# Reordering and mixing the steps of a kernel's first stage, with the key weights' memory given to gathered rows in two parts

### What is the reference?

```python
h = rmsnorm(x, norm1_g)
z = h @ w_in          # q, k, v (512 each), conv a/gate (256 each), short conv b/c/x (256 each)
a = diff_attention(rmsnorm(q), rmsnorm(k), v, lam)     # 4 heads, two softmaxes each, causal
u = silu(group_layernorm(causal_conv31(cf_a * sigmoid(cf_gate)) + cf_dw_b))
c = sc_b * causal_conv3(sc_c * sc_x)
x = x + concat(rmsnorm(a) * (1 - lam_init), u, c) @ w_out
h = rmsnorm(x, norm2_g)
q = (h @ wq).reshape(tokens, 8 heads, 2, 128)
sub = einsum("thcd,hcnd->thcn", q, keys)               # 128 keys in each half
s, i = top_k(sub, 16); sel = top_k(s[0] + s[1] pairs, 16)   # 16 experts of 16,384 per head
act = gelu(u_tab[eid] . h)
x = x + sum(softmax(sel_s) * act * v_tab[eid])
```

### What does the change do?

The list of the first stage is written out step by step in another order, in which key and value steps of different tiles are mixed with the other steps. `conv_in` becomes two steps for each pair and the taps eight steps and not five. The job `value 5` goes to the narrow accumulator. The row buffers are dealt out so that gathers 2 and 3 lie over the key weights of steps 0 to 3 and gathers 4 and 5 over those of steps 4 to 7: the first two wait for half the steps of the last key tile (`key_half`), the other two for the last two key tiles. The last two rows and not three come in halves, and the warm-up matmuls ahead of the last rows are 6 and 6, not 6 and 14. The constants NORM_LAG, TURN_LAG, QUERY_FILLS and CHOICE_AT are set and used nowhere.

```diff
--- before.py
+++ after.py
@@ -65,12 +65,13 @@
 FIRST = 2
 DIAGS = 4
 
-TAP_STEPS = 5
-
-WIDE_PROJECTIONS = [("key", 1), ("value", 1), ("key", 7), ("value", 5)]
+TAP_STEPS = 8
+
+WIDE_PROJECTIONS = [("key", 1), ("value", 1), ("key", 7)]
 EIGHT = 8
-WARM_SLOTS = {PIECES * SLOTS - 4: 6, PIECES * SLOTS - 3: 14}
-SPLIT_ROWS = 3
+WARM_SLOTS = {PIECES * SLOTS - 4: 6, PIECES * SLOTS - 3: 6}
+SPLIT_ROWS = 2
+NORM_LAG, TURN_LAG, QUERY_FILLS, CHOICE_AT = 3, 4, 1, 2
 WARM_UP = 20
 FIRST_QUERY_SLOT, MIXER_SLOT = 3, 10
 
@@ -120,71 +121,61 @@
 VALUES_LAST = 5
 
 
+def some(*step, first=0, count):
+
+    return [step + (i,) for i in range(first, first + count)]
+
+
 def prologue():
 
...
-    steps += [("conv_in", 0), ("turn_k", 2), ("conv_in", 1), ("token_rms", 2), ("glu",), ("q",)]
...
-    steps += [("conv_in", 2), ("taps", 3), ("conv_in", 3), ("turn_k", 3), ("taps", 4), ("conv_in", 4)]
...
-    steps += [("query", 0, 0, b) for b in range(QUERY_STEPS)] + [("copy_query", 0, 0), ("key_norm", 5)] + fills[:1] + [("turn_query", 0, 0), ("copy_turned", 0, 0)] + fills[1:2]
-    steps += [("match", 0, 0), ("copy_match", 0, 0)]
...
-    steps += [("first_eight",), ("gathers", 0, FIRST), ("spread_h2", 0), ("turn_k", 5)]
...
-    steps += [("key_sums", 6), ("norm2", 0), ("key_norm", 6), ("turn_k", 6), ("gathers", FIRST, FIRST + 2), ("key_sums", 7), ("gathers", FIRST + 2, FIRST + RING // 2)]
...
+    return [
+        ("split_first", 0), *some("split_w", 0, count=2), ("split_first", 1), *some("split_w", 0, first=2, count=2), ("split_x", 1),
...
+        ("constants",), ("conv_in", 0, 0), ("conv_in", 0, 1), *some("value", 2, first=3, count=2), *some("key", 2, first=5, count=1),
...
+        ("conv_in", 3, 0), ("conv_in", 3, 1), *some("value", 3, first=7, count=1), *some("key", 4, count=1), ("turn_k", 3), ("taps", 6),
+        ("conv_in", 4, 0), ("conv_in", 4, 1), ("value_out", 3), ("taps", 7), ("ln_mean",), *some("key", 4, first=1, count=2), ("ln_var",),
...
+        *some("w_out", 0, first=3, count=3), ("copy_h2", 0), *some("w_out", 0, first=6, count=1), ("norm2_sum", 0),
+        *some("w_out", 0, first=7, count=1), ("norm2_squares", 0), *some("key", 5, first=5, count=2), ("turn_h2", 0), ("rms_sum", 0),
+        *some("query", 0, 0, count=2), ("split_x", 7), *some("query", 0, 0, first=2, count=2), *some("key", 5, first=7, count=1),
+        ("copy_query", 0, 0), ("key_sums", 5), ("turn_query", 0, 0), *some("key", 6, count=1), ("copy_turned", 0, 0),
+        *some("key", 6, first=1, count=2), ("match", 0, 0), ("copy_match", 0, 0), ("first_eight",), *some("key", 7, count=1),
+        ("gathers", 0, 2), *some("key", 6, first=3, count=3), *some("key", 7, first=1, count=3), ("key_norm", 5),
+        *some("key", 7, first=4, count=3), ("turn_k", 5), *some("choose", 0, 0, count=1), ("spread_h2", 0),
+        *some("key", 6, first=6, count=1), ("gathers", 2, 4), ("norm2", 0), *some("key", 6, first=7, count=1),
+        *some("key", 7, first=7, count=1), *some("value", 5, count=1), ("key_sums", 6), *some("value", 5, first=1, count=3), ("key_norm", 6),
+        ("gathers", 4, 6), *some("value", 5, first=4, count=2), ("key_sums", 7), *some("choose", 0, 0, first=1, count=1), ("value_out", 5),
...
+        ("value_out", 7), *some("value", 7, first=6, count=2), ("gathers", 6, 10), ("turn_k", 7),
+    ]
 
 
 PROLOGUE = prologue()
@@ -220,7 +211,7 @@
     count, jobs = {w: 0 for w in places}, {}
     for step in EVERY_STEP:
         name = step[0]
-        of_many = name in ("key", "value", "w_out", "query")
+        of_many = name in ("key", "value", "w_out", "query", "conv_in")
         if name not in kind or (of_many and step[-1] != 0):
             continue
         job = step[:-1] if of_many else step
@@ -270,7 +261,7 @@
     w_hi = mem.sb("w_hi", [P, 2, KT, DA], F32R)
     over = Memory(nc, at, mem.at)
     places = [over.sb(f"rows{i}", [P, 2 * D]) for i in range(RING)]
-    rows = places[0:2] + places[4:6] + places[2:8:4] + places[3:8:4]
+    rows = places[0:8:4] + places[1:8:4] + places[2:8:4] + places[3:8:4]
 
     at = mem.at
     w_out = mem.sb("w_out", [P, KT, D])
@@ -431,6 +422,7 @@
         x_mid_ready, rms2_squared, rms2_asked, rms2_root, h2_ready = (
             sem("x_mid_ready"), sem("rms2_squared"), sem("rms2_asked"), sem("rms2_root"), sem("h2_ready"))
         eight_ready, value_half = sem("eight_ready"), sem("value_half")
+        key_half = sem("key_half")
         seeded, exp_asked, exp_ready, expert_ready, topped = (
             sem("seeded"), sem("exp_asked"), sem("exp_ready"), sem("expert_ready"), sem("topped"))
         gathered = [sem(f"gathered{i}") for i in range(RING + FIRST)]
@@ -627,8 +619,10 @@
 
                     pool.wait_ge(*full("query", 0, 0))
                 if g == FIRST:
-
-                    pool.wait_ge(*full("key", TT - 1))
+                    pool.wait_ge(key_half, 1)
+                if g == FIRST + RING // 4:
+                    for n in (TT - 2, TT - 1):
+                        pool.wait_ge(*full("key", n))
                 if g == FIRST + RING // 2:
                     pool.wait_ge(value_half, 1)
                 if g == FIRST + RING * 3 // 4:
@@ -694,16 +688,17 @@
                 begin("own_root")
                 pe.matmul(place("own_root")[:, 0:COLS], ones[:], own_sum[:], start=True, stop=True).then_inc(fills("own_root"), 1)
 
-            def conv_in(j):
-                pe.wait_ge(own_ready, 1)
-                pe.wait_ge(w_conv_loaded[j], 16)
-                begin("conv_in", j)
+            def conv_in(j, i):
+                if i == 0:
+                    pe.wait_ge(own_ready, 1)
+                    pe.wait_ge(w_conv_loaded[j], 16)
+                    begin("conv_in", j)
                 first = CONV_FROM[j]
-                for i in range(2):
-                    for k in range(KT):
-                        last = pe.matmul(place("conv_in", j)[:, i * COLS + first:(i + 1) * COLS], w_conv[j % 2][:, k, i * P:(i + 1) * P],
-                                         own[:, k, first:], start=(k == 0), stop=(k == KT - 1))
-                last.then_inc(fills("conv_in", j), 1)
+                for k in range(KT):
+                    last = pe.matmul(place("conv_in", j)[:, i * COLS + first:(i + 1) * COLS], w_conv[j % 2][:, k, i * P:(i + 1) * P],
+                                     own[:, k, first:], start=(k == 0), stop=(k == KT - 1))
+                if i == 1:
+                    last.then_inc(fills("conv_in", j), 1)
 
             def q():
                 pe.wait_ge(w_q_loaded, 16)
@@ -741,6 +736,8 @@
                     last.then_inc(fills(kind, n), 1)
                 if (kind, n, k) == ("value", TT - 1, KT // 2 - 1):
                     last.then_inc(value_half, 1)
+                if (kind, n, k) == ("key", TT - 1, KT // 2 - 1):
+                    last.then_inc(key_half, 1)
 
             def group_mean(job, source, ready):
                 pe.wait_ge(ready, 1)
@@ -920,7 +917,9 @@
                 act.wait_ge(own_asked, 1)
                 act.activation(own_rms[:], own_rms[:], ACT.Sqrt).then_inc(own_root, 1)
 
-            def conv_in(j):
+            def conv_in(j, i):
+                if i == 0:
+                    return
                 act.wait_ge(*full("conv_in", j))
                 first = CONV_FROM[j]
                 act.activation(conv_z[:, 2 * j:2 * j + 2, first:], place("conv_in", j)[:, 0:2 * COLS].rearrange("p (c t) -> p c t", c=2)[:, :, first:],
```

More of the change, by code:

```diff
@@ L134, in prologue @@
-    steps += [("conv_in", 0), ("turn_k", 2), ("conv_in", 1), ("token_rms", 2), ("glu",), ("q",)]
-    steps += key(3)[:5] + [("q_sums",), ("taps", 0)] + key(3)[5:] + [("q_norm",), ("token_rms", 3), ("taps", 1), ("split_x", 4)]
-    steps += value(3)[:2] + [("turn_q",)] + value(3)[2:] + [("key_sums", 3), ("taps", 2), ("value_out", 3), ("key_norm", 3)]
-    steps += [("conv_in", 2), ("taps", 3), ("conv_in", 3), ("turn_k", 3), ("taps", 4), ("conv_in", 4)]
-    a = attention_steps(0)
-    steps += [("ln_mean",)] + key(4)[:2] + [("ln_var",)] + key(4)[2:] + a[:1] + [("ln_out",)] + a[1:2]
@@ L141, in prologue @@
[L141 to L175, removed]
@@ L176, in prologue @@
-    steps = steps
-    fills += key(6) + key(7)
-    steps += [("query", 0, 0, b) for b in range(QUERY_STEPS)] + [("copy_query", 0, 0), ("key_norm", 5)] + fills[:1] + [("turn_query", 0, 0), ("copy_turned", 0, 0)] + fills[1:2]
-    steps += [("match", 0, 0), ("copy_match", 0, 0)]
-    fills = fills[2:]
-    steps += [("first_eight",), ("gathers", 0, FIRST), ("spread_h2", 0), ("turn_k", 5)]
-    steps += fills
-    steps += [("key_sums", 6), ("norm2", 0), ("key_norm", 6), ("turn_k", 6), ("gathers", FIRST, FIRST + 2), ("key_sums", 7), ("gathers", FIRST + 2, FIRST + RING // 2)]
@@ L184, in prologue @@
[L184 to L187, removed]
+    return [
+        ("split_first", 0), *some("split_w", 0, count=2), ("split_first", 1), *some("split_w", 0, first=2, count=2), ("split_x", 1),
```

(38 more changed lines are left out.)

### What does the profiler show before the change?

One profiled execution on the slowest core, in us unless ns is written; L12 is line 12 of the kernel. 1 busy time (PEld: TensorE's weight loads), 2 busy tenths in 40 slices (PEclk: granted clock), 3 DMA queues, 4 the chain that ended last, 5 costly groups with the idle time before them and its releaser, 6 DMA issues.

```text
span 581.6 us, 5753 instructions; the slowest of 8 cores (576.8 to 581.6 us)
## 1 busy us (share of the span) xinstructions
PE 428.7 (74%) x1810; PEld 209.5 (36%) x1810; DVE 327.6 (56%) x801; ACT 216.2 (37%) x554; POOL 171.7 (30%) x168
## 2 busy tenths in 40 slices
PE   7989989989985676849667747656755856656667
PEld 6779677746752233424112202110310210101014
DVE  3887495525483655752875394476358338544433
ACT  4643133423242455663352324324224333422222
POOL 3032110111632133232634234332332343332340
PEclk9999998999999599788997777666766675555658
DMA  7998428330899999999999999999999999999995
GB/s 220 328 340 295 181 74 291 145 127 0 264 317 341 342 331 344 341 337 337 335 331 338 343 345 331 330 338 331 336 336 347 330 344 333 329 339 350 343 329 191
DMA packets 26862, 172.76 MB, mean 297 GB/s; under 512 B 3152, under 2 KB 3280, under 8 KB 9040
## 3 DMA queue, kind: packets, MB, share of 16 engines
q0 software_dynamic: 18864, 134.23, 68.2%
q1 hardware_dynamic: 7664, 37.91, 19.2%
q10 hardware_dynamic: 304, 0.27, 0.2%
HBM read 171.87 MB, written 0.52 MB: 296 GB/s over the span
## 4 chain that ended last, share of the span: by engine, by line
DMA 43%; PE 32%; DVE 14%; ACT 5%; issue 3%; SPq 1%; POOL 1%; DVEq 0%; ACTq 0%; POOLq 0%
DMA rows<-in_table,expert 35%; PE out_ps L738 9%; PE out_ps L882 6%; DVE rows L1417 6%; PE turn_ps L704 3%; PE turn_ps L835 3%; DMA wq_late<-in_wq 3%; DMA w_kv<-in_w_kv 2%; PE wide_ps L738 2%; DMA wq_pair<-in_wq 2%; PE turn_ps L775 2%; PE wide_ps L758 1%; PE wide_ps L712 1%; ACT act_out L1071 1%; DMA w_conv<-in_w_conv 1%
## 5 line engine op out<-in xcount | busy, mean ns | idle before, releaser
L882 PE MATMUL out_ps<-rows,diag 128*64 128x512 f32 x512 | 193.6, 854 | 126.1 <-ACT diag L1074 124.9
L1417 DVE CUSTOM_DVE_ANT_0 rows<-rows,h 128x1024 f32<-128x1024 f32 x128 | 155.4, 1224 | 123.6 <-DMA rows<-in_table,expert 121.0
L651 POOL DMA_INDIRECT rows<-in_table,expert x125 | 135.5, 1084 | 265.9 <-PE out_ps L882 242.7
L882 PEld LDWEIGHTS out_ps<-rows,diag 128*64 128x64 f32 x512 | 34.6, 174 | 250.3 <-ACT diag L1074 239.1
L1069 ACT ACTIVATE act_out<-act_in 128x1 f32<-128x1 f32 x128 | 25.8, 202 | 218.8 <-DVE act_in L1417 218.6
L1074 ACT ACTIVATE diag<-ident_dup,act_out 128x64 f32<-128x64 f32 x128 | 44.5, 348 | 4.2
L656 POOL TENSOR_TENSOR group_r<-group_r,minus_half 128x8 f32<-128x8 f32 x11 | 20.0, 1814 | 67.5 <-DVE group_r L1212 67.4
L1071 ACT ACTIVATE act_out<-act_out,gate 128x1 f32<-128x1 f32 x128 | 37.7, 294 | 4.2
L704 PE MATMUL turn_ps<-own,w_conv 128*128 128x188 f32 (+2 forms) x160 | 23.4, 310 | 2.7 <-DMA w_conv<-in_w_conv 2.7
L704 PEld LDWEIGHTS turn_ps<-own,w_conv 128*128 128x128 f32 x160 | 22.9, 205 | 3.2 <-issue 3.1
L835 PE MATMUL turn_ps<-wq_pair,h2T 128*64 128x256 f32 x160 | 21.7, 416 | 2.0 <-DMA wq_pair<-in_wq 1.2
(11 more groups left out here) (213 smaller groups left out, 606.1 us busy)
## 6 DMA issues: line engine op xcount, KB each, us to landing
wq_pair<-in_wq SPq DMA_DIRECT2D x3, 2048.0 KB, 12.3
w_conv<-in_w_conv SPq DMA_DIRECT2D x5, 1024.0 KB, 6.6
w_kv<-in_w_kv SPq DMA_DIRECT2D x8, 512.0 KB, 12.4
x_tok<-in_x_tok SPq DMA_DIRECT2D x8, 512.0 KB, 13.0
w_out<-in_w_out SPq DMA_DIRECT2D x2, 2048.0 KB, 10.4
wq_late<-in_wq SPq DMA_DIRECT2D x2, 2048.0 KB, 14.5
w_q<-in_w_q SPq DMA_DIRECT2D x1, 2048.0 KB, 18.0
rows<-in_table,expert POOLq DMA_INDIRECT x125, 20.0
```

Of the source, the lines that this page charges most:

```text
L651: pool.indirect_dma_start(rows[buffer][:], None, table, bass.IndirectOffsetOnAxis(ap=expert[:, g:g + 1], axis=0)).then_inc(gathered[buffer ...
L882: last = pe.matmul(sum_place(g // SLOTS, half), diag[g % DIAGS][:], rows[rows_at(g)[0]][:, D + half * HALF:D + (half + 1) * HALF], start=F ...
L1417: dve.tensor_tensor_reduce(out=row[:, 0:D], in0=row[:, 0:D], in1=h2[g // SLOTS][:], scale=1.0, scalar=0.0, op0=ALU.mult, op1=ALU.add, accu ...
```

### How fast was the old version?

| | |
|---|---|
| median of 3 runs | 584.95 us (584.06 to 586.7) |
| profiled execution | 583.39 us |
| its span on the slowest core | 581.6 us (the cores: 576.8 to 581.6) |
| TensorE busy | 428.7 us, 74% |
| VectorE busy | 327.6 us, 56% |
| ScalarE busy | 216.2 us, 37% |
| GpSimd busy | 171.7 us, 30% |
| bytes moved by DMA | 172.76 MB, 134.23 MB of it by gathers |
| share of the chain that ended last | DMA 43%, TensorE 32%, VectorE 14% |

### What did the forecast say?

DMA was taken to bound the kernel from the first gather on, TensorE to set the time ahead of it. First gather 2.5, hole 1.2 and tail 0.3 sum to 4.0 us: 581.0 us from 584.95, range 577.5 to 584.8.

### What happened to the run time?

The edit saved 0.86% of the run time.

The change took the kernel from 584.92 us (median of 10 runs) to 579.94 us (median of 9), a ratio of 0.9914 (95% interval 0.9900 to 0.9927): faster by 5.0 us. Medians here count every run, while ratios leave out runs in which half of the chip's cores went slower at a lower granted clock. The profiled execution took 581.76 us, its slowest core (core 3) 579.9 us, the others 574.1 to 578.1.

What follows compares the result with a forecast made beforehand.

Steps and rivals of the forecast that it cites:

- First gather 2.5 us earlier: End of the first stage: less TensorE idle time ahead of the first gather brings it 2.5 us earlier.
- The convolution weights, 1.5 us of wait and 0.5 us of clock: TensorE, 80 to 90 us: value and key steps between the last convolution pairs save 1.5 us wait, 0.5 us clock.
- 0.8 us of idle time filled: TensorE, 120 to 130 us: mixed steps fill half of the 1.62 us idle, gaining 0.8 us.
- The additional step ahead of match: First stage, ahead of match: three later-tile projection steps, not two, cost 0.3 us, partly covered by waiting for ScalarE's copies.
- The hole behind the first gather: DMA, 150 to 155 us: key memory freed in two parts lets the third gather go sooner, saving 1.2 us.
- The tail, 0.3 us for a shorter warm-up and one split row less: Kernel end: eight fewer warm-up matmuls and one split row less gain 0.3 us, as last sums follow landings.
- The other side: Behind the last convolution pair: late taps or attention steps delay the first gather 3 us, 588 us; slower by over 0.5%: 0.10.

### Why was the prediction right in sum and off in its terms?

**The main cause: the first gather comes earlier on every core, and most on the late ones, because the new order of steps leaves TensorE fewer waits ahead of it.** With the order changed alone the kernel took 580.14 us against 583.35 us, ratio 0.9940: by the ratio 3.5 us of the 5.0. The time follows the first gather because DMA is 0.99 busy behind it, before and after. In the profiled executions the first gather came 1.0 to 4.5 us earlier, core by core; the latest moved from 144.81 to 140.64, the mean over cores from 142.2 to 139.6.

**I had forecast 581.0 us and 579.94 came,** inside 577.5 to 584.8 and in the direction that I held likeliest; the gain was 5.0 us for 4.0. That the sum is so close is luck: the first gather and the tail were each too small by about 1 us or more, and the hole was counted at 1.2 us and shows no clear gain.

**First gather 2.5 us earlier: right in mechanism, too small.** The latest came 4.2 us earlier. The step that failed is the size of both terms that I read from core 7.

The convolution weights, 1.5 us of wait and 0.5 us of clock, were worth more. On core 7, the latest, TensorE waited 2.66 us for them, and the 32 matmuls behind took 5.51 us where they take 3.84 without the wait, so the clock alone cost 1.7 us. In the changed kernel core 7 is 2.7 us earlier at the layer norm's mean, the step behind that pair, with one projection step more done.

The rest, 0.8 us of idle time filled less 0.3 us for an additional step, was read from one window of 10 us. From the mean to the first gather every core took 51.4 to 51.5 us before and 49.6 to 49.7 after, 1.7 us or more.

The two parts of the order were also run alone. With the new order up to the last taps and the old one behind, the kernel gained 2.7 us (ratio 0.9954), and the latest core was 2.3 us earlier at the mean, the earliest 0.25 us. With the new order from the mean on and the old one ahead of it, it gained 1.6 us (ratio 0.9973, interval 0.9946 to 1.0000).

I had also not asked why core 7 was late. Before, the first gathers lay 4.35 us apart (140.46 to 144.81), after 1.83. The first projection matmuls lay alike: 8.32 to 10.47 before, 8.43 to 10.42 after. The old order let that lateness grow, as late cores wait longer for the convolution weights (2.7 us on core 7, 0.8 us on core 4); the new order doesn't.

**The wait for convolution weights as the one thing to fill: not enough.** Four projection steps moved into it, and nothing else, brought 0.6 us (ratio 0.9989, interval 0.9977 to 1.0002). The wait went, and the latest core reached the mean 0.9 us earlier with four steps more done. But those steps had covered ScalarE's exponentials, where TensorE then waited 2.2 us and its clock fell to 0.73. The projection steps are a fixed stock of cover. The new list had only one step less to do ahead of the query, and yet far less idle time: 2.16 to 0.39 us in 60 to 95 and 2.46 to 0.96 in 95 to 125 on core 4. It deals the steps singly and lets heads of attention run ahead of one another; which of the two does it wasn't run apart.

On core 4 the granted clock was 1.00 in 100 to 105 us in the kernel before. With the four steps moved it was 0.73 there, a mean between the levels of 1.2 and 2.4 GHz, and TensorE had been busy for 2.79 of the 5 us ahead. The Trainium skill says in "TensorE: Matmul & The Clock Gate", Part 1, that the default state is throttled and activity releases the throttle. The trace agrees.

**The additional step ahead of match, 0.3 us: too small by itself.** From the first query step to the first match step the time was 5.42 us on core 4 before and 6.79 after: 1.37 us, the full price of the two steps more that stand between them. One step fewer stands ahead of the query, so the count of one more ahead of match was right, and it cost more than 0.3 us; the waits that the order took away outweigh it.

**The hole behind the first gather, 1.2 us: a step that failed.** With the key weights' memory free in two parts the third gather no longer had to wait, and the hole in the transfers was to be time saved. It was filled, DMA 0.99 in 145 to 150 where it is 0.54 with that memory handed over whole, on cores with first gathers at the same time. But the changed kernel was 0.5 us faster than the kernel that differs in this alone (580.45 against 580.97 us), which can't be told from nothing. I had taken the filled hole as saved in full. At 40 us behind the first gather 0.34 MB more had been moved, 1.0 us of transfer. At 400 us it was 0.15 MB (133.52 against 133.37), less than such kernels differ by: with the order alone and the memory whole it was 133.78 MB. By what the lead was lost isn't shown. In the old order, with the two gathers put ahead of a norm on GpSimd, the two parts went with a kernel 2.6 us slower (585.96 against 583.35 us, ratio 1.0045). There the inverse root of that norm began at 146.85 and not at 143.47 us, and TensorE was idle for 2.33 us until the norm was there. The Trainium skill says in "Trainium Architecture — The Big Picture", Inside one NeuronCore, that each engine has its own instruction stream and is tied to the others only by semaphores. The trace agrees and shows the other side of it: within one stream the order is a wait too, and no semaphore names it, here 3.4 us for the inverse root.

**The tail, 0.3 us for a shorter warm-up and one split row less: too small.** I had written that the last sums follow landings. On five of the eight cores, all four late ones among them, they followed the warm-up: on core 3 its 28 instructions (two for each of 14 matmuls) took 3.32 us up to 574.76, with DMA at 0.10 and 0.00 in 573 to 575. The new tail alone gained 1.3 us (582.22 against 583.35 us by the medians, ratio 0.9978, interval 0.9965 to 0.9991). Order and tail together make 0.9940 times 0.9978, that is 0.9918, beside the 0.9910 (0.9879 to 0.9940) measured for the two in one kernel and the 0.9914 for the whole change. The two edits of the tail, the shorter warm-up and the one split row less, were not run apart.

**The other side,** taps or attention steps coming late behind the last convolution pair, didn't happen: the wait there is 0.4 us on core 4 after, where it was 1.3.

### What carries over to other kernels?

When the slowest of several cores is the metric, read the milestone that sets the end on every core of the profile, and look for the waits that only the late ones have. Work that is used as cover is finite: before moving it into a visible wait, ask what it covers where it stands. A filled hole in a saturated transfer stage is worth at most its bytes, and is priced by a run beside one that lacks it; and warm-up ahead of the last step has to end with its data.

### What did the runs show of the hardware that I had not expected?

Cores of one launch with the same program reached the first gather up to 4.35 us apart (140.46 to 144.81), and which cores are late changes from run to run (0, 3, 5 and 7 before; 0, 3, 4 and 7 with the new tail alone, where core 4 is at 144.39). The late ones were late already at the first projection matmul, by up to 2.15 us (8.32 to 10.47), and by up to 3.7 us at the first convolution pair (45.83 to 49.57). With the old order the difference grew up to the first gather (2.4 to 3.85 us with the new tail alone), with the new one it stayed (2.4 to 2.55 with the order alone). What delays the first matmul no run here varied.

After 2.33 us of idle time TensorE ran 150 to 155 at 0.66 of its clock on average, that is partly at 1.2 GHz, and the gather that hung on the steps behind came 3.0 us later (166.05 against 163.02). After 2.66 us of idle time on core 7 of before the clock was 0.75 in 90 to 95, and 32 matmuls took 5.51 us for 3.84: a wait's clock cost more than half of the wait again.
